# A streaming-encoder layer on 8 cores: order of the attention tiles, and which engine normalises the residual

## The chip, the cores and the metric

The kernel runs on the 8 cores of one Trainium2 chip, one batch element on each. The metric is the device time in microseconds (us) of the slowest core, the median of several runs. TensorE (PE) multiplies matrices, ScalarE (ACT) applies functions, VectorE (DVE) and GpSimd (POOL) do elementwise work, and SyncE (SP) issues DMA transfers.

## The reference

One layer, on x of 2048 tokens by 1024 channels per core:

- Mixer: `h = x @ w_in`, split into differential attention (4 heads, rotary, value width 128, softmax over all keys up to the own chunk of 64 tokens, `p0 - lam * p1`, then an RMS norm) and chunked attention (8 heads of width 64 over the own chunk and the 8 before, with a clipped relative-position bias). Both are concatenated and projected: `y = concat @ w_o`.
- `x = LN(alpha * x + y)`; `LN(v) = (v - mean) * rsqrt(var + eps) * g + b`
- Cross attention of 4 heads into 256 memory tokens, then `x = LN(alpha * x + y)` again.
- MLP: `square(relu(x @ w_up)) @ w_down`, width 4096, then `x = LN(alpha * x + y)`.

## The kernel before

Each core works alone. One list, `ORDER`, is built ahead of time, and every engine walks it and does its own part of each unit, in order. Semaphores tie the engines together: `ready` waits until TensorE has filled a PSUM slot, `emptied` waits until it has been read. Nothing is reordered at run time, so a unit that waits on one engine holds everything behind it on that engine.

The list has four parts.

1. Projections with the rotary turn.
2. Attention (`attention_order`). 144 differential units `("d", g, h, i)` (query block g of 256, head h, key block i of 256), then 112 chunk units `("c", G, hp, kt)` (query group G of 512, head pair hp, key tile kt of 128). Each has a score unit `A` and a values unit `V`. Scores go to two PSUM pairs in turn: `A m+2` and `A m+3` are listed ahead of `V m` and `V m+1`. ScalarE takes the exponential (line 987 differential, 993 chunk). A chunk tile near the query group first gets its bias from VectorE (line 1231); `BIASED` holds these. A tile at an edge of the band, or on the diagonal, is masked by a POOL memset (lines 664 and 668) between exponential and values; `MASKED` holds these. The differential groups run i = 0 .. g, so the masked tile closes the group; there `V` comes before the next scores if its number is even. The chunk groups run kt = 4G-4 .. 4G+3, and tiles from 4G-1 on have a bias.
   Between them stand fillers, each with a cost: the remaining projections, the products of the memory path, and in the chunk part the output projections `wo` of tokens 0 to 1023. `fill` takes the next one as soon as what is owed (a rate times `share(m)` for each values unit) covers 0.2 of its cost at the opening of a group, 1.2 elsewhere. POOL issues a weight piece right behind the unit that frees its buffer (line 631).
3. Cross attention (`cross_order`): for each G the scores `S`, softmax sums `z` and outputs `vo`, with the remaining `wo` and the transpositions `tr` around them. `z` is inverted by ScalarE (lines 1035, 1037) and applied by VectorE (line 1318). `vo` waits for `z` of all four heads.
4. The MLP: `up` (ScalarE relu, line 1043; VectorE square, line 1324) and `dn`. The first `up` units are in the cross part.

The first two norms. Behind each `wo` or `vo` VectorE adds the residual in place in `X[t]` (line 1292), which frees the PSUM pair, and takes the statistics (1140 to 1143). The unit `("ln", ln, G)` normalises four tiles: ScalarE makes the reciprocal deviation (1009, 1011), VectorE overwrites `X[t]` with the normalised value in float32 (1299), and ScalarE casts it to bfloat16 in `xn` (1016), which TensorE transposes in `tr` (869). The unit `("af", ln, t)` lets POOL multiply by the gain and add the shift in place (lines 637, 639); it waits for the cast. The next residual addition waits for it (`s_aff`). For tokens 0 to 511 both units stand in the chunk part.

Of the kernel before, what the change touches and what calls it, by code (L numbers as in the profile page):

```python
# [14 lines left out]
ALU = mybir.AluOpType  # L15
# [23 lines left out]
DIFF_UNITS = [("d", g, h, i) for p in range(4) for h in range(4) for g in DIFF_SEQ[2 * p:2 * p + 2] for i in range(g + 1)]  # L39


def chunk_kts(G):
    return list(range(max(0, 4 * G - 4), 4 * G + 4))
# [62 lines left out]
def fill_order():  # L106
# [10 lines left out]
    for G in range(2):  # L117
        behind = max(m for m in range(N_DIFF, len(ATT)) if ATT[m][1] == G) + 5
        wo = [(("wo", t), 3.5, behind) for t in range(4 * G, 4 * G + 4)]
        if G == 0:  # L120
            c += wo + [(("ln", 0, 0), 0.0, 0)] + [(("af", 0, t), 0.0, 0) for t in range(4)]
        else:
            c += wo[:2] + [(("tr", 0, 0, half), 1.0, 0) for half in range(2)] + wo[2:]
# [3 lines left out]
def attention_order():  # L127
# [49 lines left out]
    return o + [f[0] for f in fills[1]] + [("ln", 0, 1)] + [("af", 0, t) for t in range(4, 8)]  # L177


def cross_order():  # L180
    o = []

    def normal(ln, G):
        return [("ln", ln, G)] + [("af", ln, t) for t in range(4 * G, 4 * G + 4)]
# [18 lines left out]
    o += scores(0, wo[8:9], wo[9:12]) + values_around(0, turn(0, 1))  # L203
    o += scores(1, wo[12:13], normal(0, 2) + normal(1, 0) + wo[13:15]) + values_around(1, turn(0, 2)) + wo[15:16]
    o += scores(2, turn(1, 0), normal(0, 3) + normal(1, 1)) + values_around(2, turn(0, 3))
    o += scores(3, turn(1, 1) + ups[:1], normal(1, 2)) + values_around(3, turn(1, 2)) + normal(1, 3)
    return o + ups[1:] + turn(1, 3)
# [103 lines left out]
def build_program():  # L311
# [29 lines left out]
    with ExitStack() as st:  # L341
# [167 lines left out]
        s_rstd = [sem(f"ln_rstd{i}") for i in range(2)]  # L509
        s_xh = [sem(f"ln_unit{i}") for i in range(2)]  # L510
# [102 lines left out]
        def _(e):  # L613
# [19 lines left out]
            def affine(ln, t):  # L633
                e.wait_ge(s_xn[ln], t + 1)
# [50 lines left out]
        def _(e):  # L685
# [24 lines left out]
            for it in ORDER:  # L710
# [55 lines left out]
                elif k == "V":  # L766
# [9 lines left out]
                    if kind == "d":  # L776
                        for q2 in range(2):
                            for q in range(2):
# [3 lines left out]
                                for t in range(2):  # L782
                                    j = e.matmul(PS[4 + t][:, q * 129:(q + 1) * 129], p[:, t, c:c + 128],  # L783
                                                 VA[:, 2 * i + q2, h, 0:129], start=i == 0 and q2 == 0 and q == 0,
# [102 lines left out]
                elif k == "vo":  # L887
                    t = it[1]
                    G = t // 4
                    if t % 4 == 0:  # L890
                        emptied(e, *[("z", G, h) for h in range(4)])
# [4 lines left out]
                    for half in range(2):  # L896
                        j = chain(PS[b + half], [(PX[:, c, ts], VP[:, c, half * 512:(half + 1) * 512]) for c in range(8)])
# [25 lines left out]
        def _(e):  # L923
# [13 lines left out]
            for it in ORDER:  # L937
# [67 lines left out]
                elif k == "ln":  # L1005
# [6 lines left out]
                    if G:  # L1012
                        ready(e, ("tr", ln, G - 1, 1))
                    for i in range(4):
                        e.wait_ge(s_xh[ln], 4 * G + i + 1)
                        e.copy(xn[ln][i], X[4 * G + i]).then_inc(s_xn[ln], 1)  # L1016
# [416 lines left out]
```

## Time and profile before

| | us |
|---|---|
| Median of 3 runs (1265.47 to 1266.79) | 1266.07 |
| Profiled execution, its own time | 1267.16 |
| Its span on the slowest core | 1265.6 |
| Spans of the 8 cores | 1261.0 to 1265.6 |
| Busy: PE, DVE, ACT, POOL | 1068.8, 634.7, 471.0, 311.3 |

The profile shows one execution, on its slowest core. The busy times overlap, as the engines run side by side; the time is set by the chain of waits between them. A row of the timeline gives start, duration, engine, line and operation, and in brackets the idle time of the engine before it and who ended it. The granted clock (PEclk) is the share of 2.4 GHz that TensorE had; 0.5 is 1.2 GHz.

### The profile page before, as it was taken

The page shows a single profiled execution, that of the slowest core. Times are in us where ns is not written, and L with a number is a line of the kernel's source. Part 1 is how long each engine was busy: PE and PEld are TensorE (multiplying, and loading weights), DVE is VectorE, ACT ScalarE, POOL GpSimd, SP SyncE. Part 2 cuts the span into 40 slices and gives each one's busy share as a digit, 9 for nine tenths or more (in the row PEclk, how much of TensorE's full clock was granted, in tenths as well). Part 3 has the DMA queues.
Part 4 walks back from the last instruction along what each step waited for, and adds up shares of the span by engine and source line. Part 5 has one row for each costly group of instructions (what it writes and reads, how often), then busy time and mean ns, then how long its engine had stood idle before and what let it go on. Part 6 is the DMA issues. An engine that isn't in the chain of part 4 may idle for free.

```text
span 1265.6 us, 19235 instructions; the slowest of 8 cores (1261.0 to 1265.6 us)
## 1 busy us (share of the span) xinstructions
PE 1068.8 (84%) x6810; PEld 548.3 (43%) x6912; DVE 634.7 (50%) x953; ACT 471.0 (37%) x639; POOL 311.3 (25%) x252
## 2 busy tenths in 40 slices
PE   3999888889876674566898768999999999999994
PEld 1444554555653332233443434444444444444441
DVE  2445235364635644334476775883333333333897
ACT  3442655555654434344514254430022012002442
POOL 3446000000110003200503957850000000000577
PEclk9999999999989676667799789999999999999998
DMA  9905211020776620000300041214044040402122
GB/s 144 190 1 81 55 18 17 2 34 1 94 108 121 160 54 1 1 1 2 100 1 1 1 67 30 38 34 67 1 67 60 8 66 1 67 1 34 67 84 116
DMA packets 40811, 63.13 MB, mean 50 GB/s; under 512 B 2192, under 2 KB 28176, under 8 KB 40720
## 3 DMA queue, kind: packets, MB, share of 16 engines
q0 software_dynamic: 31760, 38.28, 21.0%
q1 hardware_dynamic: 8960, 23.63, 5.4%
q8 instruction: 59, 0.97, 0.3%
q14 instruction: 32, 0.26, 0.1%
HBM read 89.68 MB, written 8.39 MB: 77 GB/s over the span
## 4 chain that ended last, share of the span: by engine, by line
PE 71%; DVE 13%; issue 7%; ACT 6%; POOL 2%; DMA 1%; DVEq 1%; ACTq 0%; POOLq 0%
PE psall L696 61%; PE psall L783 3%; DVE arena L1299 2%; PE psall L755 2%; ACT arena L987 2%; ACT arena L993 2%; DVE psall L1231 2%; PE psall L763 1%; PE psall L702 1%; DVE arena L1292 1%; DMA arena<-x 1%; PE psall L795 1%; PE psall L869 1%; DVE arena L1140 1%; POOL arena L637 1%
## 5 line engine op out<-in xcount | busy, mean ns | idle before, releaser
L696 PE MATMUL psall<-arena 128*128 128x512 bf16 (+1 forms) x3738 | 843.3, 382 | 46.9 <-DVE arena L1318 8.6
L696 PEld LDWEIGHTS psall<-arena 128*128 128x128 bf16 x3840 | 375.8, 100 | 487.4 <-issue 86.6
L1043 ACT ACTIVATE arena<-psall 128x1024 f32<-128x1024 f32 x64 | 65.4, 1024 | 304.2 <-PE psall L696 294.7
L987 ACT ACTIVATE arena<-psall 128x1024 bf16<-128x1024 f32 (+1 forms) x144 | 131.4, 975 | 82.8 <-PE psall L755 82.7
L1324 DVE TENSOR_TENSOR arena<-arena 128x1024 bf16<-128x1024 f32 x64 | 99.8, 1569 | 109.3 <-ACT arena L1043 109.3
L993 ACT ACTIVATE arena<-psall 128x1024 bf16<-128x1024 f32 (+3 forms) x112 | 74.9, 702 | 89.1 <-DVE psall L1231 77.8
L637 POOL TENSOR_TENSOR arena<-arena 128x1024 f32<-128x1024 f32 x32 | 80.1, 2504 | 99.7 <-ACT arena L1016 99.7
L783 PE MATMUL psall<-arena 128*128 128x129 bf16 x1088 | 79.8, 223 | 20.3 <-POOL arena L664 9.6
L1349 DVE TENSOR_TENSOR arena<-arena,psall 128x1024 f32<-128x1024 f32 x47 | 57.3, 1219 | 71.1 <-PE psall L696 71.1
L783 PEld LDWEIGHTS psall<-arena 128*128 128x128 bf16 x1088 | 67.5, 99 | 40.4 <-issue 34.1
L639 POOL TENSOR_TENSOR arena<-arena 128x1024 f32<-128x1024 f32 x32 | 80.0, 2499 | 4.9 <-POOL arena L637 0.4
L763 PE MATMUL psall<-arena 64*128 64x512 bf16 (+3 forms) x224 | 42.0, 399 | 29.0 <-ACT arena L993 28.8
L702 PE MATMUL psall<-arena 128*128 128x128 bf16 x336 | 30.2, 237 | 36.9 <-DMA arena<-x 18.1
L1292 DVE SCALAR_TENSOR_TENSOR arena<-arena,psall 128x1024 f32<-128x1024 f32 x32 | 39.0, 1220 | 40.4 <-PE psall L696 40.4
L795 PE MATMUL psall<-arena 128*128 128x65 bf16 x560 | 36.9, 226 | 26.4 <-POOL arena L668 22.9
L755 PE MATMUL psall<-arena 64*128 64x256 bf16 (+1 forms) x576 | 46.7, 270 | 11.6 <-ACT arena L987 10.5
L1231 DVE TENSOR_TENSOR psall<-psall,arena 128x512 f32<-128x512 f32 (+1 forms) x76 | 42.3, 594 | 20.9 <-PE psall L763 20.1
L1299 DVE TENSOR_SCALAR arena<-arena 128x1024 f32<-128x1024 f32 x32 | 49.2, 1597 | 6.7 <-ACT arena L1011 6.7
L654 POOL TENSOR_TENSOR arena<-arena 128x512 bf16<-128x512 f32 x32 | 40.5, 1267 | 45.8 <-DVE arena L1173 45.7
L679 POOL TENSOR_TENSOR arena<-arena 128x1024 f32<-128x1024 f32 x15 | 39.7, 2649 | 47.6 <-ACT arena L1060 46.5
L631 POOL DMA_DIRECT2D arena<-w_down x8 | 6.1, 757 | 181.5 <-PE psall L696 181.5
L795 PEld LDWEIGHTS psall<-arena 128*128 128x128 bf16 x560 | 29.6, 118 | 42.2 <-issue 38.5
(115 smaller groups left out, 743.8 us busy)
## 6 DMA issues: line engine op xcount, KB each, us to landing
arena<-x SPq DMA_DIRECT2D x4, 2048.0 KB, 15.6
arena<-w_up POOLq DMA_DIRECT2D x8, 1024.0 KB, 13.1
arena<-w_down POOLq DMA_DIRECT2D x8, 1024.0 KB, 11.1
out<-arena SPq DMA_DIRECT2D x15, 512.0 KB, 2.6
arena<-w_in POOLq DMA_DIRECT2D x6, 1024.0 KB, 11.8
arena<-x POOLq DMA_DIRECT2D x16, 256.0 KB, 20.3
arena<-lnp SPq DMA_DIRECT2D x3, 1024.0 KB, 11.0
arena<-arena SPq DMA_DIRECT2D x32, 64.0 KB, 6.2
```

Of the source, the lines that this page charges most:

```text
L637: step(e.tensor_tensor(X[t], X[t], GB[ln][:, 0, :], ALU.mult))
L639: e.tensor_tensor(X[t], X[t], GB[ln][:, 1, :], ALU.add).then_inc(s_aff[ln], 1)
L696: i = e.matmul(out, lhs, rhs, start=n == 0, stop=n == len(pairs) - 1)
L755: j = e.matmul(PS[b + t][:, 256 * q:256 * q + 256 - a], QKT[rows, 4 + h, kt * 128:(kt + 1) * 128], QKT[rows, h, g * 256 + a:g * 256 + 256] ...
L783: j = e.matmul(PS[4 + t][:, q * 129:(q + 1) * 129], p[:, t, c:c + 128], VA[:, 2 * i + q2, h, 0:129], start=i == 0 and q2 == 0 and q == 0, ...
L795: j = e.matmul(PS[4 + t][:, (c0 + n) * 65:(c0 + n + 1) * 65], p[:, t, n * 128:(n + 1) * 128], VB[:, kt, 2 * hp + t, 0:65], start=opens(m) ...
L987: empties(e.activation(p[:, :, 0:w], pspair(b)[:, :, 0:w], AF.Exp, scale=0.125), it)
L993: empties(e.activation(p[:, :, 0:w], pspair(b)[:, :, 0:w], AF.Exp, scale=0.125), it)
L1043: empties(e.activation(rl[n % 2].rearrange("p (t n) -> p t n", t=2), pspair(b), AF.Relu), it)
L1231: e.tensor_tensor(pp, pp, BT[:, 2 * hp:2 * hp + 2, j0:j0 + wa], ALU.add).then_inc(s_bias, 1)
L1299: e.tensor_scalar(X[t], X[t], mv[:, ln, t, 0:1], rstd[:, ln, t:t + 1], ALU.subtract, ALU.mult).then_inc(s_xh[ln], 1)
L1324: e.tensor_tensor(HID[G][:, 2 * jj:2 * jj + 2, :], r2, r2, ALU.mult).then_inc(s_sq, 1)
```

## The change

1. In a differential group the masked tile i = g comes first, then 0 .. g-1. Accumulation starts at `opens(m)`, and the combination of both softmax parts is done at `closes(m)`.
2. `chunk_kts` alternates: 4G-4, 4G, 4G-3, 4G+1, 4G-2, 4G+2, 4G-1, 4G+3 (0, 3, 1, 2 for G = 0).
3. `("ln", ln, G)` on VectorE is now one small product for four tiles, `nmr = -mean * rstd`. The new unit `("xn", ln, t)` is one ScalarE activation, `X[t] * rstd + nmr` in bfloat16. The new unit `("xh", ln, t)` is the same activation in float32, in place. The affine of POOL waits for `xh`.
4. In the chunk part only `ln` and `xn` of tokens 0 to 511 remain (each `xn` has the cost 1.0 for the planner); `xh` and `af` of them, and the whole norm of tokens 512 to 1023, are in `cross_order`, where the order is written anew: `cast` (ln and xn) where the norm was, `affine` (xh and af) later.
5. `vo` takes channels 0 to 5 of its sum first and waits for the last head's `z` only ahead of channels 6 and 7. Two `up` units, not one, stand ahead of the last `z`.

```diff
-DIFF_UNITS = [("d", g, h, i) for p in range(4) for h in range(4) for g in DIFF_SEQ[2 * p:2 * p + 2] for i in range(g + 1)]
+DIFF_UNITS = [("d", g, h, i) for p in range(4) for h in range(4) for g in DIFF_SEQ[2 * p:2 * p + 2]
+              for i in [g] + list(range(g))]
 def chunk_kts(G):
-    return list(range(max(0, 4 * G - 4), 4 * G + 4))
+    if G == 0:
+        return [0, 3, 1, 2]
+    return [kt for n in range(4) for kt in (4 * G - 4 + n, 4 * G + n)]
...
-            c += wo + [(("ln", 0, 0), 0.0, 0)] + [(("af", 0, t), 0.0, 0) for t in range(4)]
+            c += wo + [(("ln", 0, 0), 0.0, 0)] + [(("xn", 0, t), 1.0, 0) for t in range(4)]
...
-    return o + [f[0] for f in fills[1]] + [("ln", 0, 1)] + [("af", 0, t) for t in range(4, 8)]
+    return o + [f[0] for f in fills[1]]
...
-    def normal(ln, G):
-        return [("ln", ln, G)] + [("af", ln, t) for t in range(4 * G, 4 * G + 4)]
+    def cast(ln, G):
+        return [("ln", ln, G)] + [("xn", ln, t) for t in range(4 * G, 4 * G + 4)]
+
+    def affine(ln, G):
+        return [(k, ln, t) for t in range(4 * G, 4 * G + 4) for k in ("xh", "af")]
...
-    o += scores(0, wo[8:9], wo[9:12]) + values_around(0, turn(0, 1))
-    o += scores(1, wo[12:13], normal(0, 2) + normal(1, 0) + wo[13:15]) + values_around(1, turn(0, 2)) + wo[15:16]
-    o += scores(2, turn(1, 0), normal(0, 3) + normal(1, 1)) + values_around(2, turn(0, 3))
-    o += scores(3, turn(1, 1) + ups[:1], normal(1, 2)) + values_around(3, turn(1, 2)) + normal(1, 3)
-    return o + ups[1:] + turn(1, 3)
+    o += affine(0, 0) + scores(0, wo[8:9], cast(0, 1) + wo[9:10] + affine(0, 1) + wo[10:12])
+    o += values_around(0, turn(0, 1))
+    o += scores(1, wo[12:13], cast(0, 2) + cast(1, 0) + wo[13:14] + affine(0, 2) + wo[14:15])
+    o += values_around(1, turn(0, 2)) + wo[15:16] + affine(1, 0)
+    o += scores(2, turn(1, 0), cast(0, 3) + cast(1, 1)) + values_around(2, turn(0, 3)) + affine(0, 3) + affine(1, 1)
+    o += scores(3, turn(1, 1) + ups[:2], cast(1, 2)) + values_around(3, turn(1, 2)) + cast(1, 3)
+    return o + ups[2:5] + affine(1, 2) + ups[5:] + turn(1, 3) + affine(1, 3)
...
             def affine(ln, t):
-                e.wait_ge(s_xn[ln], t + 1)
+                e.wait_ge(s_xh[ln], t + 1)
...
-                        emptied(e, *[("z", G, h) for h in range(4)])
+                        emptied(e, *[("z", G, h) for h in range(3)])
...
-                    for half in range(2):
-                        j = chain(PS[b + half], [(PX[:, c, ts], VP[:, c, half * 512:(half + 1) * 512]) for c in range(8)])
+                    for cs in (range(6), range(6, 8)):
+                        if t % 4 == 0 and cs[0] == 6:
+                            emptied(e, ("z", G, 3))
+                        for half in range(2):
+                            for c in cs:
+                                j = e.matmul(PS[b + half], PX[:, c, ts], VP[:, c, half * 512:(half + 1) * 512],
+                                             start=c == 0, stop=c == 7)
...
-                    if G:
-                        ready(e, ("tr", ln, G - 1, 1))
-                    for i in range(4):
-                        e.wait_ge(s_xh[ln], 4 * G + i + 1)
-                        e.copy(xn[ln][i], X[4 * G + i]).then_inc(s_xn[ln], 1)
+                elif k == "xn":
+                    ln, t = it[1:]
+                    e.wait_ge(s_rstd[ln], t // 4 + 1)
+                    e.wait_ge(s_nmr[ln], t // 4 + 1)
+                    if t >= 4 and t % 4 == 0:
+                        ready(e, ("tr", ln, t // 4 - 1, 1))
+                    e.activation(xn[ln][t % 4], X[t], AF.Identity, scale=rstd[:, ln, t:t + 1],
+                                 bias=nmr[:, ln, t:t + 1]).then_inc(s_xn[ln], 1)
+                elif k == "xh":
+                    ln, t = it[1:]
+                    e.wait_ge(s_xn[ln], t + 1)
+                    e.activation(X[t], X[t], AF.Identity, scale=rstd[:, ln, t:t + 1],
+                                 bias=nmr[:, ln, t:t + 1]).then_inc(s_xh[ln], 1)
...
-                    if i == g:
+                    if closes(m):
                         diff_combine(g, h)
...
-                    for t in range(4 * G, 4 * G + 4):
-                        e.tensor_scalar(X[t], X[t], mv[:, ln, t, 0:1], rstd[:, ln, t:t + 1], ALU.subtract,
-                                        ALU.mult).then_inc(s_xh[ln], 1)
+                    e.scalar_tensor_tensor(nmr[:, ln, 4 * G:4 * G + 4], mv[:, ln, 4 * G:4 * G + 4, 0], -1.0,
+                                           rstd[:, ln, 4 * G:4 * G + 4], ALU.mult, ALU.mult).then_inc(s_nmr[ln], 1)
```

## Rows read from the trace of the kernel before

**Rows 1.** The page's chain of waits: shares of the span by engine.

```profile
PE 71%; DVE 13%; issue 7%; ACT 6%; POOL 2%; DMA 1%; DVEq 1%; ACTq 0%; POOLq 0%
```

**Rows 2.** Stretches: length, busy us (x instructions) by engine, clock, DMA share, GB/s.

```profile
515.00:612.00 97.00, 67.04 (x566) 36.34 (x571) 42.15 (x79) 45.78 (x70) 4.07 (x28) 0.66 0.01 2
612.00:850.00 238.00, 211.49 (x1081) 101.73 (x1101) 167.38 (x181) 95.55 (x128) 143.47 (x60) 0.93 0.17 36
```

**Rows 3.** Waits of PE, 130 to 405: us in total, times, longest.

```profile
PE psall L783 <- POOL arena L664: 9.6, 6, 2.2
```

**Rows 4.** Timeline, 327 to 334: POOL's transfer and mask, PE's values products.

```profile
329.41 0.87 POOL L631 DMA_DIRECT2D arena<-w_mv  x1 [9.10 <-PE psall L696]
330.27 0.23 POOL L664 MEMSET arena<- 64x128 f32 x1
...
330.64 0.50 PE L783 MATMUL psall<-arena 128*128 128x129 bf16 x6 [1.78 <-POOL arena L664]
```

**Rows 5.** Timeline, 470 to 545: the norm inside the chunk part.

```profile
492.89 5.04 DVE L1299 TENSOR_SCALAR arena<-arena 128x1024 f32<-128x1024 f32 x4 [2.46 <-ACT arena L1011]
...
495.04 2.34 POOL L637 TENSOR_TENSOR arena<-arena 128x1024 f32<-128x1024 f32 x1 [13.39 <-ACT arena L1016]
...
514.70 0.61 PE L795 MATMUL psall<-arena 128*128 128x65 bf16 x6 [21.65 <-POOL arena L668]
```

**Rows 6.** Groups by shape, ACT, 405 to 612: busy, mean ns, idle before.

```profile
L993 ACT ACTIVATE arena<-psall 128x1024 bf16<-128x1024 f32 x28 | 28.7, 1025 | 55.9 <-DVE psall L1231 55.9
L993 ACT ACTIVATE arena<-psall 128x768 bf16<-128x768 f32 x28 | 22.6, 807 | 2.6 <-PE psall L763 2.5
L993 ACT ACTIVATE arena<-psall 128x512 bf16<-128x512 f32 x28 | 16.7, 597 | 21.9 <-DVE psall L1231 21.9
L993 ACT ACTIVATE arena<-psall 128x256 bf16<-128x256 f32 x28 | 10.7, 381 | 8.7 <-PE psall L763 8.7
```

**Rows 7.** Timeline, 545 to 640: one round of a head pair without filler.

```profile
597.23 1.30 DVE L1231 TENSOR_TENSOR psall<-psall,arena 128x512 f32<-128x512 f32 x2
...
598.02 1.72 ACT L993 ACTIVATE arena<-psall 128x1024 bf16<-128x1024 f32 x2 [1.44 <-DVE psall L1231]
...
599.19 0.40 PE L763 MATMUL psall<-arena 64*128 64x256 bf16 x2 [0.87 <-ACT arena L993]
599.69 1.03 DVE L1231 TENSOR_TENSOR psall<-psall,arena 128x512 f32<-128x512 f32 x2 [1.17 <-PE psall L763]
...
605.65 1.30 DVE L1231 TENSOR_TENSOR psall<-psall,arena 128x512 f32<-128x512 f32 x2 [1.72 <-PE psall L763]
```

**Rows 8.** Timeline of PE, 604 to 850: products, idle spans and what ended them.

```profile
652.95 39.66 PE L696 MATMUL psall<-arena 128*128 128x512 bf16 x180
700.00 1.87 PE L869 MATMUL psall<-arena 128*128 128x128 bf16 x16 [7.39 <-DVE arena L1292]
702.95 1.87 PE L869 MATMUL psall<-arena 128*128 128x128 bf16 x16 [1.08 <-DVE arena L1292]
706.18 27.12 PE L696 MATMUL psall<-arena 128*128 128x512 bf16 x115 [1.36 <-DVE arena L1292]
...
740.69 8.57 PE L696 MATMUL psall<-arena 128*128 128x512 bf16 x32 [5.17 <-DVE arena L1318]
...
757.93 23.39 PE L696 MATMUL psall<-arena 128*128 128x512 bf16 x99 [6.89 <-DVE arena L1292]
...
790.43 8.75 PE L696 MATMUL psall<-arena 128*128 128x512 bf16 x32 [3.43 <-DVE arena L1318]
```

**Rows 9.** Timelines of DVE and ACT, 604 to 850: norms, and a transposition's evacuation.

```profile
689.33 9.29 DVE L1299 TENSOR_SCALAR arena<-arena 128x1024 f32<-128x1024 f32 x4 [1.74 <-ACT arena L1011]
...
701.97 2.79 ACT L1025 ACTIVATE arena<-psall,arena 128x512 bf16<-128x512 bf16 x4 [2.22 <-PE psall L869]
```

**Rows 10.** Groups by shape: ACT from 1150 on, POOL from 612 to 850.

```profile
L1057 ACT ACTIVATE arena<-arena 128x1024 f32<-128x1024 f32 x8 | 9.9, 1240 | 0.7
...
L637 POOL TENSOR_TENSOR arena<-arena 128x1024 f32<-128x1024 f32 x28 | 70.8, 2528 | 86.3 <-ACT arena L1016 86.3
```

More of the change, by code:

```diff
@@ L509, in build_program @@
         s_rstd = [sem(f"ln_rstd{i}") for i in range(2)]
+        s_nmr = [sem(f"ln_shift{i}") for i in range(2)]
         s_xh = [sem(f"ln_unit{i}") for i in range(2)]
@@ L783, in _ @@
                                     j = e.matmul(PS[4 + t][:, q * 129:(q + 1) * 129], p[:, t, c:c + 128],
-                                                 VA[:, 2 * i + q2, h, 0:129], start=i == 0 and q2 == 0 and q == 0,
+                                                 VA[:, 2 * i + q2, h, 0:129], start=opens(m) and q2 == 0 and q == 0,
                                                  stop=False, skip_group_check=True)
```

## The prediction

> **What bounds the kernel now.** I read the chain of waits first. TensorE holds 71% of it, VectorE 13% [rows 1]. The stretches say where TensorE is not full [rows 2]. Cross attention (612 to 850) has 211.5 of 238 us busy at 0.93. The later part of the chunk attention (515 to 612) has 67 of 97 at 0.66. The MLP behind both is touched by nothing of the change. I then asked, stretch by stretch, for whom TensorE waited. Three places answer to the diff.
>
> (a) Differential part: 9.6 us in 6 waits for a POOL memset, the diagonal mask [rows 3]. The timeline shows why [rows 4]. The mask takes 0.23 us, but the queue first issues a weight transfer (0.87 us) that a filler product has just released, so the values of the *closing* tile start 1.78 us late.
>
> (b) Chunk part at 493: VectorE normalises four token tiles (5.04 us), POOL then runs eight affine operations (2.34 us the first) with the next masks queued behind them, and TensorE idles 21.65 us [rows 5].
>
> (c) Cross attention: six idle spans before TensorE, 7.39, 1.08, 1.36, 5.17, 6.89 and 3.43 us, 25.3 together [rows 8]. Four are released by line 1292, the residual addition that frees a PSUM pair. It is late because eight `tensor_scalar` of two norms precede it on VectorE, four of them alone 9.29 us [rows 9]. The other two are released by line 1318, the last head's softmax scaling, for which `vo` waits whole.
>
> **Step 1, diagonal tile first in the differential groups.** Nothing is added: the same tiles, masks and fillers. The planner counts each differential tile as 1.0 and looks only at group ends, so the fillers keep their places. The closing tile no longer needs POOL. Its exponential is 1.02 instead of 0.81 us wide, but that stands under the filler product ahead of it, as the 0.87 us issue began only when that was done, so no new wait. Following each weight piece's releasing unit in the old order to the next values tile, one opening tile gets the transfer ahead of its mask (group (2,3), after `qk 15,3`), a transposition of 0.6 us covering it: I give back 0.8. 9.6 − 0.8 = **−8.8 us**. Ends: 0 (every wait turns up at the opening tile) to −9.6.
>
> **Step 2, no affine in the chunk part.** The 21.65 goes; so does the VectorE work that stood in it. What is late next is the exponential of the following tiles. Behind it now come four `xn` of ScalarE: float32 with a scale and a bias from memory, priced by the same form in the final norm, 1.24 us [rows 10], five in all with the two small ones. ScalarE's exponentials there take 1.02, 0.81, 0.60 and 0.38 us for the four widths [rows 6], 5.6 per head pair in a period of 8.42 [rows 7], so most of the five fits into gaps; 1.5 is left on the path. **−20.1 us**, ends −15 and −22.
>
> **Step 3, key tiles alternating.** Two PSUM pairs carry the scores in turn. Now pairs of tiles are (512b, 384b), (256b, 128b), (128, 256), (384, 512b), b with bias, and one round takes 8.42 us: 597.23 to 605.65 [rows 7]. A biased step in a slot is the exponential, 0.15 until the next score product starts (1.02 after 598.02, against 599.19), 0.50 until VectorE starts on a 256-wide tile (599.69) and 0.79 until the next exponential (597.23 to 598.02). For a 384-wide tile I take 0.60 and for a 512-wide one 0.72 in place of 0.50, estimates from the 0.40 us of the 256-wide product. Afterwards the second slot has four biased tiles in line. Exponentials there start: 512-wide at 0; 384-wide at 1.02 + 0.15 + 0.60 + 0.79 = 2.56; 256-wide at 2.56 + 0.81 + 0.15 + 0.50 + 0.79 = 4.81; 128-wide only at 7.0, as ScalarE is in the first slot's 512-wide tile from 5.98 (its own chain: 4.18 + the values products until 4.75 + 0.72 + 0.51 for a bias 128 wide); the next 512-wide at 7.0 + 0.38 + 0.15 + 0.72 + 0.79 = 9.04. So a round without filler costs 0.62 more, though the widths of each pair now sum to 640. Rounds with an output projection (16 products) hide one pair either way; I count them equal. Three to four rounds without filler: **+2 us**. Ends: +10 (all 16 rounds) and −10 (the even pairs take a third of what these waits cost; unbiased exponentials then cover VectorE's bias).
>
> **Step 4, cross attention.** VectorE loses seven groups of norms (28 operations; four took 9.29 and, alone, 5.04) and gets a tiny product per group. ScalarE gets `xn` at 1.24 and 32 `xh`, also 1.24, 4.96 a group; POOL gets four more tiles, 5.06 each [rows 10]. The four waits on line 1292 (16.7 us) go: nothing then stands before the residual additions. The two `vo` waits (8.6) shrink by 12 products that need only three heads, 12 x 0.22 = 2.6 each, to 2.6 and 0.8: −25.3 + 3.4 = −21.9. TensorE also ran slow behind each idle span: 115, 32, 99 and 32 products at 0.236, 0.268, 0.236 and 0.273 against 0.220 each [rows 8], 6.6 us over; I take 5.5 back. One new wait: ahead of `S(3,0)` ScalarE has a transposition's evacuation (2.79 [rows 9]), then eight `xh`, 9.9 us, and the casts of two groups before that leave it some 2.5 us behind, while TensorE has two transpositions (half of 1.87 each at the full clock), two `vo` and one score tile of 16 products at 0.22: 1.9 + 7.0 + 3.5 = 12.4 us. 12.7 + 2.5 − 12.4: +2.7 (rounded). In all **−24.7 us**. Ends −12 and −32.
>
> Cover of POOL: its affines now start with the cross part. Twenty tiles stand before `vo 15`'s residual addition: 20 x 5.06 = 101 us, where the addition comes about 172 us in (196 before, less 26, plus one `up` of 3.5 moved ahead). So POOL is covered by 70 us. Behind the two shifted `ups` squares and `relu` have four PSUM pairs of slack, 13.8 us against at most 5 + 2.8 of extra ScalarE work: 0, and 4.96 for a group that falls outside it. Weight pieces 17 to 19 are issued by POOL at `wo 15` and `tr(0,3,1)`, with fewer affines ahead of them than now: 0.
>
> The sum against the profiled execution: 1267.16 − 8.8 − 20.1 + 2 − 24.7 = 1215.6. That execution (span 1265.6 and 1.6 around it) lies 1.1 above the median of the runs, 1266.07. Forecast **1214 us**.
>
> **Two rules of the skill.** The profile prices the norm at 1.26 us on VectorE (5.04 for four) and 1.24 on ScalarE. The Trainium skill, "ScalarE: Activation LUTs", Rules for kernel authors, says to use VectorE and not ScalarE for multiply and add. By that rule the change goes the wrong way and ScalarE would be the queue that TensorE meets: the first rival. The rows speak for it only once, at `S(3,0)`. The profile also shows four norms at 5.04 us, where POOL joins half way [rows 5], and at 9.29, where it has the norm before in hand [rows 9]. The Trainium skill, "SBUF — State Buffer", SBUF: two separate sides, says that only VectorE and GpSimd lock each other out there and ScalarE never waits; by it the two forms of row agree, and `xh` costs the same beside POOL.
>
> **Rivals.** *ScalarE is the new queue.* Each of eight `xh` groups stands ahead of an exponential or evacuation that TensorE wants; a product tile (3.5 us) covers the rest: 8 x (4.96 − 3.5) = 12, in place of my 2.7, some products at the slow clock again: 1226. For it: ScalarE works in order, and groups of eight are placed ahead of `S`. Against: 95.6 us busy in 238 [rows 2]. Chance 0.15.
> *The bias chain rules every round.* 16 x 0.62 = 10 in place of 2, and chunk products stay at the 0.66 clock: 1223. For: four biased tiles in one slot. Against: fillers cover it. 0.10.
> *The even pairs help.* Step 3 is −8: 1204. For: score products wait for ScalarE's line 993, 0.87 us in the row at 599.19. 0.12.
> *POOL holds the residual additions.* In the cross part a tile's affine, now beside ScalarE's float32 reads and writes of neighbouring tiles, takes longer than 172/20 = 8.6 us; `vo 12` to `vo 15` then wait. From 11.2 us a tile the kernel is slower than before; at 12.5 it ends 78 us later, at 1292. For: 32 tiles on one queue in 230 us. Against: 5.06 a tile is the mean of 28, many of them beside VectorE's norms. Slower by any cause, this the clearest: 0.04.
> *The stall of 21.65 only moves, and (c) with it* (the work removed from the one engine is wanted at the same moment from another): within 0.2% of before, 1265, 0.02.
> My own forecast has 0.57 and, alone, 1207 to 1221.
>
> Range: the own one, widened to the even pairs below and to ScalarE's queue above: 1202 to 1229. Faster by over 0.2% (2.5 us, what a measurement can tell from no change): 0.94; within it 0.02; slower 0.04.
>
> **What would show it.** Step 1: waits of line 783 on the memset near zero. Step 2: no idle span over 5 us between 430 and 600, POOL without affines there, `xn` near 1.24. Step 3: round period without filler near 9.1; 8.4 or less, and the step was wrong. Step 4: no wait on line 1292 above 1.5 us; a wait of 2 to 3 us before `vo 8`, under 1 before `vo 12`, one near 2.7 on an exponential at `S(3,0)`; the stretch from the first `S` to the end of `tr(1,3)` 25 us shorter; the MLP part as long as before. Residual additions waiting for line 639, or a chunk part longer than 185 us from its first score tile, would make the forecast wrong.

## The result, and the profile after

The changed kernel takes 1230.78 us (median; its runs 1229.89 to 1231.26) against 1266.07: a ratio of 0.972, 95% interval 0.9703 to 0.9737. The gain is 35 us where 52 were forecast, and the time lies 1.8 us above the range. One further run (1389 us), and some in the comparisons below, had some cores at a lower granted clock and are left out throughout.

The first look is at where the time went, by stretches that can be cut at the same instructions in both traces. The table gives the median over the eight cores (for the first differential tile: its start). One core alone misleads here: the slowest one, core 4, spent 276.8 us in the differential part before, 3 more than the median.

| from ... to | before | after | change | forecast |
|---|---|---|---|---|
| start ... first differential exponential | 127.6 | 127.1 | -0.5 | 0 |
| ... first chunk exponential | 273.8 | 267.9 | -5.9 | -8.8 (step 1) |
| ... first exponential of cross attention | 214.6 | 205.2 | **-9.4** | -18.1 (steps 2, 3) |
| ... third group of `up` | 218.8 | 200.6 | -18.2 | -24.7 (step 4) |
| ... end | 428.4 | 425.9 | -2.5 | 0 |
| span | 1263.6 | 1226.8 | -36.9 | -51.6 |

The last mark but one is set by ScalarE and not by TensorE. TensorE starts on the third group of `up` at 795.76 (core 4), but its `relu` stands behind four `xh` and begins at 802.39:

```profile
797.86 4.64 ACT L1038 ACTIVATE arena<-arena 128x1024 f32<-128x1024 f32 x4
```

Cut one `relu` later, the fourth stretch is 222.2 us before and 201.6 after, and the last 425.0 in both. So the -2.5 of the last row belongs to step 4, and the MLP is as long as before, as forecast.

The chain of waits of after, which answers to [rows 1], shows little: ScalarE rose from 6 to 8% of it.

```profile
PE 71%; DVE 12%; ACT 8%; issue 7%; DMA 1%; DVEq 0%; POOL 0%; ACTq 0%; POOLq 0%
```

The stretches say more (columns as in [rows 2]: length; busy and instructions of PE, PE loads, DVE, ACT, POOL; clock, DMA share, GB/s):

```profile
500.00:596.00 96.00, 64.80 (x528) 34.35 (x529) 41.21 (x75) 47.08 (x70) 5.18 (x30) 0.66 0.02 6
596.00:830.00 234.00, 224.56 (x1187) 107.18 (x1187) 142.10 (x165) 137.44 (x164) 158.10 (x66) 0.98 0.20 35
```

Cross attention is nearly full now: 9.4 us idle of 234 instead of 26.5 of 238, at 0.98 of the clock instead of 0.93. The later chunk part is what it was, 31 us idle in 96 at 0.66.

TensorE's waits in the differential part (us in total, times, longest), against [rows 3]:

```profile
PE psall L793 <- DVE arena L1154: 11.6, 8, 2.3
...
PE psall L793 <- POOL arena L674: 2.0, 2, 1.6
```

The memset went from 9.6 to 2.0. The wait for VectorE's combination (line 1154, before 1131) was smaller before:

```profile
PE psall L783 <- DVE arena L1131: 7.8, 6, 1.8
```

The chunk part and the cross part, same columns:

```profile
PE psall L773 <- ACT arena L1008: 40.2, 50, 3.6
```

```profile
PE psall L911 <- DVE arena L1340: 3.7, 3, 1.5
PE psall L706 <- ACT arena L1055: 2.2, 1, 2.2
PE psall L911 <- DVE arena L1315: 1.8, 2, 1.1
PE psall L879 <- ACT arena L1033: 1.7, 3, 0.7
```

The first row, of 400 to 620, holds the main finding: chunk *score* products (line 773) wait 40.2 us for the exponential that empties their slot. The kernel before has this row too:

```profile
PE psall L763 <- ACT arena L993: 28.8, 42, 2.3
```

So the stall of 21.65 us is gone, and 11.4 us of new waiting has come.

### The profile page after: what moved, and what is told of

The parts are those of the page before. It is cut to its first block, busy times and chain, and to the rows that moved or that the text cites. A ratio compares the mean times of both kernels' runs of the same rounds, so it can differ in the third digit from the quotient of the medians.

```text
span 1228.3 us, 19412 instructions; the slowest of 8 cores (1223.0 to 1228.3 us)
## 1 busy us (share of the span) xinstructions
PE 1074.0 (87%) x6912; PEld 545.1 (44%) x6912; DVE 601.7 (49%) x929; ACT 510.1 (42%) x671; POOL 312.8 (25%) x252
## 4 chain that ended last, share of the span: by engine, by line
PE 71%; DVE 12%; ACT 8%; issue 7%; DMA 1%; DVEq 0%; POOL 0%; ACTq 0%; POOLq 0%
PE psall L706 58%; PE psall L793 3%; ACT arena L1008 3%; PE psall L911 2%; DVE psall L1254 2%; ACT arena L1002 2%; PE psall L773 2%; PE psall L765 2%; PE psall L712 1%; DVE arena L1315 1%; DMA arena<-x 1%; DVE arena L1294 1%; ACT arena L1033 1%; PE psall L879 1%; DVE arena L1163 1%
## 5 line engine op out<-in xcount | busy, mean ns | idle before, releaser
L706 PE MATMUL psall<-arena 128*128 128x512 bf16 (+1 forms) x3584 | 800.0, 382 | 23.5 <-DVE arena L1241 7.6
L706 PEld LDWEIGHTS psall<-arena 128*128 128x128 bf16 x3584 | 350.1, 100 | 441.9 <-issue 71.4
L1066 ACT ACTIVATE arena<-psall 128x1024 f32<-128x1024 f32 x64 | 65.2, 1023 | 297.8 <-PE psall L706 297.2
L1346 DVE TENSOR_TENSOR arena<-arena 128x1024 bf16<-128x1024 f32 x64 | 108.7, 1711 | 109.0 <-ACT arena L1066 108.9
L647 POOL TENSOR_TENSOR arena<-arena 128x1024 f32<-128x1024 f32 x32 | 82.2, 2570 | 63.7 <-ACT arena L1038 63.6
L793 PE MATMUL psall<-arena 128*128 128x129 bf16 x1088 | 79.3, 223 | 15.7 <-DVE arena L1154 11.6
L793 PEld LDWEIGHTS psall<-arena 128*128 128x128 bf16 x1088 | 66.9, 99 | 34.8 <-issue 28.3
L649 POOL TENSOR_TENSOR arena<-arena 128x1024 f32<-128x1024 f32 x32 | 79.8, 2494 | 4.9 <-POOL arena L647 0.4
L911 PE MATMUL psall<-arena 128*128 128x512 bf16 x256 | 56.9, 379 | 5.5 <-DVE arena L1340 3.7
L689 POOL TENSOR_TENSOR arena<-arena 128x1024 f32<-128x1024 f32 x15 | 41.0, 2736 | 48.0 <-ACT arena L1083 46.9
L664 POOL TENSOR_TENSOR arena<-arena 128x512 bf16<-128x512 f32 x32 | 40.5, 1266 | 45.1 <-DVE arena L1196 45.0
L678 POOL MEMSET arena<- 64x64 f32 x48 | 6.9, 144 | 165.7 <-ACT arena L1008 165.7
L1340 DVE TENSOR_TENSOR arena<-arena,psall 128x1024 bf16<-128x1024 bf16 x16 | 19.5, 1217 | 51.5 <-ACT psall L1060 51.5
## 6 DMA issues: line engine op xcount, KB each, us to landing
arena<-x SPq DMA_DIRECT2D x4, 2048.0 KB, 15.7
arena<-x POOLq DMA_DIRECT2D x16, 256.0 KB, 19.2
```

What stands on the lines that cost most here:

```text
L647: step(e.tensor_tensor(X[t], X[t], GB[ln][:, 0, :], ALU.mult))
L649: e.tensor_tensor(X[t], X[t], GB[ln][:, 1, :], ALU.add).then_inc(s_aff[ln], 1)
L706: i = e.matmul(out, lhs, rhs, start=n == 0, stop=n == len(pairs) - 1)
L911: j = e.matmul(PS[b + half], PX[:, c, ts], VP[:, c, half * 512:(half + 1) * 512], start=c == 0, stop=c == 7)
L1066: empties(e.activation(rl[n % 2].rearrange("p (t n) -> p t n", t=2), pspair(b), AF.Relu), it)
L1346: e.tensor_tensor(HID[G][:, 2 * jj:2 * jj + 2, :], r2, r2, ALU.mult).then_inc(s_sq, 1)
```

## Experiments

Times are medians. The kernel before took about 1269 us on the chips of e1, e2, e5, e8 and of x1, x2, x3, e7; about 1266 on that of a0, e9, e10, e11; 1266.2 (one run) beside y1, y3, e3, e4 and 1267.4 (one run) beside y2, y4. The changed kernel itself hardly moves with the chip (1230.8; 1231.2 as a0, below), so differences under 3 us between chips are not read from times but from the chunk part in the traces: "chunk" is the table's third stretch, median over the cores, 205.2 us in the changed kernel.

### Is it the order of the tiles?

**e1**, the changed kernel with the old tiles:

```diff
-    return [kt for n in range(4) for kt in (4 * G - 4 + n, 4 * G + n)]
+    return list(range(max(0, 4 * G - 4), 4 * G + 4))
```

> The changed kernel with the key tiles of a head pair in the old, ascending order; all else as changed. Landmarks on one core show the chunk part 8.5 us shorter than before where 18.1 was forecast: the 21.65 us stall is gone, and 13.5 us turned up in the rounds of query groups 1 to 3. Theory ORDER: most of that is the alternation, because a score tile with bias now follows every output projection, and its bias stands on VectorE behind the residual addition and statistics. Then this kernel takes 1221 to 1223 us, and the rounds of group 1 go back from 14.4, 16.2, 14.5 to about 13.9, 12.4, 13.7. Rival CAST: the rounds grew because four float32 casts with scale and bias stand in ScalarE's queue between the exponentials; the alternation costs only 0.6 us in each of four rounds without filler. Then 1228 us.

Measured 1216.11 us, ratio 0.9576 (0.9561 to 0.9591), chunk 191.8 against 205.2: the changed kernel loses 13.4 us there. Not all of it is the order of the tiles. The planner goes by the widths, so a few fillers change their place with the tiles, and the second round of the first group takes 10.7 us here against 12.1. e11 below has the old tiles too, but one filler (`vp` 1, 2, 1) where the changed kernel has it, and takes 12.1. So 1.4 of the 13.4 us are a filler's place.

**e2**, the kernel before with the new tiles and nothing else:

> The kernel before with the key tiles alternating as in the change, nothing else. Theory ORDER: the rounds of query groups 1 to 3 lose the same 8 us or so here, 1273 to 1276. Rival CAST: 1267 to 1269, the 0.6 us in the rounds without filler.

Measured 1281.54, ratio 1.009 (1.0072 to 1.0108), chunk 227.9 against 214.6. The same 12 to 13 us, without any other part of the change: 8.9 in rounds with a filler, 3.1 in the round that holds the norm's stall.

**e5**, the changed kernel whose four `xn` of the chunk part cover 8 of 1024 columns (the rest of the cast is left out):

> The changed kernel, where the four bfloat16 casts of tokens 0 to 511 in the chunk part handle 8 of 1024 columns (that part of the computation is left out), so they take some 0.2 us in place of 1.24. Theory ORDER, with 13.5 us of new round time of which 9 are the alternation: 4 us come back at most, 1227 to 1228. Rival CAST: 8 us or more, 1223 or below. My forecast had 1.5 us for them, which would give 1229.5.

Measured 1230.24, chunk 205.3. ScalarE's casts, 1.24 us each (a row of them follows), cost nothing there.

```profile
491.30 1.24 ACT L1033 ACTIVATE arena<-arena 128x1024 bf16<-128x1024 f32 x1
```

### Where the casts stand

**e8** places `ln` and `xn` behind `wo 4` and `wo 5`, with old tiles; **e11** gives `xn` the planner's cost 0 in e1, so that the four stand together:

```diff
-[(("xn", 0, t), 1.0, 0) for t in range(4)]
+[(("xn", 0, t), 0.0, 0) for t in range(4)]
```

> The changed kernel with the old tile order and the four casts of tokens 0 to 511 placed right behind the output projections 4 and 5 (two behind each), where ScalarE idles 5 to 6 us. Theory ORDER: the first kernel of this set less what the casts cost between exponentials, 1218 to 1220, the best of all. Rival CAST: 1221 to 1223, since the alternation is worth only 2.5.

> The old tile order, everything else as changed, with the planner's cost of the four casts at 0 and not 1.0: they stand together at one place (after the values of tile 189) and the transpositions of tokens 0 to 511 one place earlier. If spreading the casts matters, this is 2 to 4 us slower than the old order with the cost of 1.0; if ScalarE has room for four in a row (5 us), it is the same within 1 us.

e8: 1224.94, ratio 0.9642 (0.9623 to 0.9661), chunk 197.3 against 191.8 of e1. e11: 1223.29, ratio 0.9661 (0.9646 to 0.9677), chunk 197.5. Both lose 7 to 9 us on e1, 5.5 and 5.7 of it in the chunk part, against what I expected of e8; 1.4 of these are the filler in the first group. Casts that are free when spread one by one are not free in a row: in e11 the round that holds all four took 12.8 us instead of 9.3, with a wait of 3.1 us for the exponential behind them (waits of TensorE, 480 to 500, core 6):

```profile
PE psall L770 <- ACT arena L1005: 7.0, 8, 3.1
```

### VectorE's queue?

In the changed kernel a biased tile's addition often stands behind a residual and its statistics. **e10** does both for `wo 0` to `wo 7` two biased tiles later; **e9** does the same in e1; **a0** is the changed kernel again.

```diff
                     if ln == 0 and t < 8:
+                        pending.append([it, 2])
```

> The changed kernel, unaltered, so that it and the next three share one chip. Ratio to the kernel before 0.972 again. The kernels with the old tile order and without stood at 0.9576 and 0.972 on two chips, where the landmarks of the profiles differ by 13 us (0.0103) only; here the gap to the old order shows whether it is 13 us or 18.

> The changed kernel (alternating tiles), where VectorE takes the statistics behind an output projection of the chunk part only after two more biased score tiles (1.6 us of work moved behind them). Theory QUEUE: the alternation costs because a tile with bias is in every pair, so the one that follows a projection waits behind the residual and its statistics; then the longest rounds shrink, the one of 16.2 us to about 14.6, and the kernel gains 5 to 9 us. Rival SLOT: the cost is the chain of four biased tiles in one PSUM pair, whatever else VectorE does; then within 1 us of the changed kernel.

> The same late statistics with the old tile order. Theory QUEUE: the gain is smaller than in the alternating kernel, as only the rounds whose pair behind the projection has a bias profit: 1 to 4 us below the kernel with the old order, which would be the fastest so far. Rival SLOT: no gain in either, or the same in both.

a0: 1231.23. e10: 1230.43, chunk 205.7, nothing gained. The round of `wo 1` shrank from 16.1 to 12.7 us (median of the cores), and later rounds grew: that of `wo 3` from 16.9 to 17.6, that of `wo 4` from 14.2 to 15.5, the first without filler in G = 3 from 9.0 to 10.0. e9: 1213.82, chunk 188.1 against 191.8 of e1; by times on two chips unclear. So QUEUE has no steady price: nothing here, a gain of 3.7 us of chunk part in e9, and in y2, below, a loss.

### Is it the bias at all, or the slot?

**x1** and **x2** leave VectorE's additions out (76 of them; the texts below have the number wrong), with the new and with the old tiles:

```diff
-BIASED = [m for m in range(N_DIFF, len(ATT)) if chunk_geom(ATT[m][1], ATT[m][3])[0] < 256]
+BIASED = []
```

> The changed kernel without VectorE's bias additions (the chunk scores go to the exponential as they are; 68 additions are left out, everything else as in the changed kernel). BIAS theory (the alternating order is slow because the biased tiles' path score, VectorE addition, exponential is met in more slots, by whatever queue): without additions the order no longer matters, so this kernel and its twin in the old tile order lie within 3 us of each other, both near 1205 to 1212. WIDTH theory (the order is slow by itself: every pair of tiles now sums to 640 columns, and the masked tiles lie alone in one slot): the alternating one stays 10 to 14 us behind its twin.

> The changed kernel with the old order of the chunk key tiles and without VectorE's bias additions (left out). BIAS theory: 1205 to 1212, equal to the alternating twin within 3 us. WIDTH theory: 1202 to 1206, the alternating twin 10 to 14 us slower.

x1: 1196.04, chunk 171.2. x2: 1190.14, chunk 165.4. Both are faster than any time I had given. Neither theory has it whole: 6 us of the loss stay without any bias, 8 need it. What the 6 us are stays open; the waits below differ by 3.9. The score products' waits in 400 to 620, x1 and then x2 (with the bias 40.2 in the changed kernel, and 29.6 in e1):

```profile
PE psall L773 <- ACT arena L1008: 16.5, 36, 0.8
```

```profile
PE psall L770 <- ACT arena L1005: 12.6, 29, 0.7
```

**x3** keeps a narrow and a wide tile in each pair but shares the biased ones between the slots:

```diff
+    return [4 * G + n for n in (-4, 0, 1, -3, -2, 2, 3, -1)]
```

> The changed kernel with another order of the chunk key tiles of G = 1 to 3: 4G-4, 4G, 4G+1, 4G-3, 4G-2, 4G+2, 4G+3, 4G-1. Each pair still holds one narrow and one wide tile (640 columns, or 640), but the biased tiles are shared between the two PSUM slots (128, 384b, 384, 128b in the first; 512b, 256, 256b, 512b in the second) where the changed kernel has all four of one slot biased. SLOT theory (four biased tiles in line in one slot set the round): a good half of the 13 us comes back, 1220 to 1225. QUEUE theory (a biased tile behind an output projection waits for residual and statistics on VectorE, whichever slot it is in): 1228 to 1232.

1236.75, chunk 211.3. SLOT, the chain of my step 3, falls: with two biased tiles per slot instead of four it is not faster but slower.

### The pairs

**y1** alternates light and heavy *pairs* and keeps the tiles of each pair together; **y3** has the pairs of the changed kernel with the wide tile first:

```diff
+    return [4 * G + n for n in (-4, -3, 0, 1, -2, -1, 2, 3)]
```

```diff
+    return [4 * G + n for n in (0, -4, 1, -3, 2, -2, -1, 3)]
```

> The changed kernel with the key tiles of G = 1 to 3 in the order 4G-4, 4G-3, 4G, 4G+1, 4G-2, 4G-1, 4G+2, 4G+3: the pairs are those of before (128 and 256; 512b and 384b; 384 and 512b; 256b and 128b), only their sequence changes; a filler product stands behind the pair 4G, 4G+1. PAIR theory (the loss comes from a wide biased tile paired with a narrow one, where neither exponential nor values products cover the bias): no such pair is left, so nearly all 13 us come back, 1215 to 1220. If any departure from biased tiles last costs (the wide biased tile 4G now stands behind the narrowest pair): 1224 to 1232.

> The changed kernel with the pairs of the changed order, but the wide tile of each first: 4G, 4G-4, 4G+1, 4G-3, 4G+2, 4G-2, 4G-1, 4G+3. PAIR theory: the same pairs, but the narrow tile's score product no longer precedes the biased one's, and its exponential can run behind the wide one's; the wide tile's path begins 0.1 to 0.4 us earlier while its values come first too: no better than the changed kernel, 1229 to 1237. If only the place in the pair counts: below 1225.

y1: **1212.35**, chunk 187.4: 18 us better than the changed kernel with the same fillers beside the same rounds, and better than expected. y3: 1240.02, chunk 214.8, 10 us worse and outside both ranges; score products wait 16.0 us there for tile 4G+2, against 7.2 in the changed kernel. (My texts for these runs speak of waits before *values* products; line 773 is the score product. The waits are those of the next pair's scores for this pair's exponentials.) Sorted by the tile whose exponential ended the wait, core 4 of each, G = 1 to 3, the sums in us are:

| | before | changed | e1 | y1 |
|---|---|---|---|---|
| 4G-2 | 0 | 5.3 | 0 | 3.3 |
| 4G-1, biased | 0 | 7.1 | 0.3 | 9.9 |
| 4G, biased | 19.3 | 15.1 | 18.9 | 1.8 |
| 4G+1, biased | 3.8 | 1.2 | 3.9 | 0.8 |
| 4G+2, biased | 1.5 | 7.2 | 2.1 | 3.7 |
| 4G-4 and 4G+3 | 0.5 | 1.1 | 1.8 | 1.7 |
| all tiles | 25.0 | 37.0 | 26.9 | 21.3 |

The table has two readings. Between changed and y1, tile 4G (512 columns with a bias) has most of the difference: 13.3 of 15.7 us. Between e1 and changed it has none: the waits for 4G and 4G+1 are 6.4 us shorter in the changed kernel, and those for 4G-2, 4G-1 and 4G+2 17.2 longer. How a product hides a bias or fails to, the round of `wo 1` shows, where it shows most. Columns: start, duration, engine, line, operation, and idle time before it with its releaser. The changed kernel, core 6:

```profile
443.82 1.22 DVE L1315 SCALAR_TENSOR_TENSOR arena<-arena,psall 128x1024 f32<-128x1024 f32 x1 [6.33 <-PE psall L706]
...
445.82 0.68 DVE L1164 BATCH_NORM_STATS2 arena<-arena 128x6 f32<-128x512 f32 x1
...
446.73 0.68 DVE L1254 TENSOR_TENSOR psall<-psall,arena 128x512 f32<-128x512 f32 x1
...
447.50 1.51 ACT L1008 ACTIVATE arena<-psall 128x1024 bf16<-128x1024 f32 x2 [2.91 <-DVE psall L1254]
...
448.67 0.34 PE L773 MATMUL psall<-arena 64*128 64x384 bf16 x2 [3.64 <-ACT arena L1008]
448.94 2.08 PE L706 MATMUL psall<-arena 128*128 128x512 bf16 x6
```

Pair (4G-4, 4G) has been issued. In the list come the scores of pair (4G-3, 4G+1), then `wo 1`, then values. VectorE does the residual and statistics of `wo 0` first (443.82 to 446.81), then the bias of tile 4G, then the exponential runs until 448.5, and only then may the second score of the next pair (384 columns) enter the slot. `wo 1`, 3.6 us of ready work as y1 runs it, stands *behind* that score product: TensorE idles 3.64 us next to work that needs nothing. The same place in y1, core 6:

```profile
444.17 0.83 PE L773 MATMUL psall<-arena 64*128 64x512 bf16 x4 [0.23 <-ACT arena L1008]
...
444.93 3.63 PE L706 MATMUL psall<-arena 128*128 128x512 bf16 x16
445.13 0.68 DVE L1164 BATCH_NORM_STATS2 arena<-arena 128x6 f32<-128x512 f32 x1
...
447.07 1.29 DVE L1254 TENSOR_TENSOR psall<-psall,arena 128x512 f32<-128x512 f32 x2
447.85 1.73 ACT L1008 ACTIVATE arena<-psall 128x1024 bf16<-128x1024 f32 x2 [3.33 <-DVE psall L1254]
```

The first pair (128 and 256) has no bias, so both wide biased scores follow after 0.23 us, and `wo 1` covers statistics, both additions and nearly all of the first exponential. The round takes 11.1 us instead of 16.1. The filler hides the bias only of the pair issued just ahead of it. All seven rounds with `wo 1` to `wo 7` agree: nothing waits there for the biased tiles of that pair (4G-1 before and in e1, 4G+1 in the changed kernel, 4G and 4G+1 in y1), while 4G, in another pair, costs 15.0, 14.7 and 9.9 us of waits before, in e1 and in the changed kernel, and 0 in y1.

This explains y1. It does not explain the whole loss of the changed kernel against e1. There the 3.64 us of `wo 1` stand alone: in the other six rounds tile 4G costs 0.9 to 1.1 us, half of the 2.0 to 2.3 that it costs in e1. And e10 took 3.4 us out of this round and gained nothing. What is new in the changed kernel are many small waits for 4G-2, 4G-1 and 4G+2, whose pairs join a narrow and a wide tile; that the pairing causes them fits x3 and y3, which keep such pairs and are slower still, but is argued and not shown. A direct test, `wo` listed one score product earlier in the changed kernel, was not run.

**y2** is y1 with the late statistics of e9; **y4** has the first group in the old order 0, 1, 2, 3 as well.

> The pairs in sequence (4G-4, 4G-3), (4G, 4G+1), (4G-2, 4G-1), (4G+2, 4G+3), and residual addition and statistics of wo 0 to 7 on VectorE two biased tiles later. With the pairs covering the bias, the late statistics are worth what they were with the old tile order (2.3 us there): 1209 to 1211. If the delay only moves, as in the narrow and wide pairs (0.8): 1211 to 1213.

> The same with the first query group in the old order 0, 1, 2, 3. In the old order that group took 31.9 us of a trace against 33.3 in the new one, its second round 10.7 against 12.1: 1.4 us less than the kernel without this edit, 1207 to 1210. If the 1.4 us is taken up by the transfer of the next projection: no difference.

1216.6 and 1216.43, chunk 190.7 in both against 187.4, so both are slower than y1: with the filler over them the statistics are best left where they are. In y4 the second round of the first group gains its 1.4 us (10.7 against 12.1), and the groups behind give it back. y1 is the fastest version run, 18 us below the changed kernel and 54 below the one before.

### The other steps

**e3** has the masked differential tile last again (`for i in range(g + 1)`); **e4** lets `vo` wait for `z` of four heads (`range(4)`); **e7** keeps the new order but normalises on VectorE (`tensor_scalar`, cast on ScalarE, no `xh`).

> The changed kernel with the masked tile of a differential group last again. By step 1 of the forecast: +8.8 (8 to 10), so 1238 to 1241, the waits of the values products for the POOL memset back in the differential part. A rival (the wait was covered by something else that moved): within 3 us of the changed kernel.

> The changed kernel in which the first vo of each group waits for the softmax sums of all four heads before its first product. By step 4: 12 products of 0.22 us less cover at each of four groups, at most 2.6 each where the sum comes late; two such places were in the trace of before, so +3 to +6, 1234 to 1237. A rival (the new order alone had already made the sums early): within 2 us.

> The order of the changed kernel, its affine placed later and its tiles alternating, but the normalisation on VectorE as before (tensor_scalar in place, ScalarE only casts, no xh). If step 4's gain comes from the engine (VectorE relieved of 28 norms): residual additions wait again behind norms, TensorE for line 1292 at several places of the cross part, cross part 10 to 17 us longer than in the changed kernel, 1242 to 1250 in all. If it comes from the new order alone: 1230 to 1234.

e3: 1235.69, +4.9 and between the two forecasts, the differential part 273.7 us against 267.9, and the row of [rows 3] is back:

```profile
PE psall L792 <- POOL arena L673: 9.7, 6, 2.2
PE psall L792 <- DVE arena L1153: 7.9, 6, 1.8
```

e4: 1231.0 to 1233.8, spans +1.4 in the median: the split is worth 1 to 3 us, not 3 to 6. Its waits of `vo` for `z`:

```profile
PE psall L911 <- DVE arena L1340: 8.6, 2, 5.2
```

e7: 1256.12, ratio 0.9874 (0.9806 to 0.9943) where the changed kernel has 0.972. Spans are 24 us longer, more than I expected, and the cross part to the third group of `up` takes 220.0 us, nearly what it took before (218.8) and not 200.6. The residual additions are late again:

```profile
PE psall L879 <- DVE arena L1309: 8.5, 2, 7.4
PE psall L911 <- DVE arena L1309: 7.8, 2, 6.4
PE psall L706 <- ACT arena L1060: 5.9, 2, 3.6
```

So the cross part's gain comes from the engine, not from the new order.

## Why the prediction was wrong, point by point

**Step 1: -8.8, measured -5.9.** The mask's wait fell by 7.6, as worked out, but 3.8 of it turned up at the wait for the combination of the group before: [rows 4] had the closing tile at 330.64 waiting 1.78 for the mask; now values products start at 331.72 (core 0) behind 2.34 of waiting for line 1154. With the mask out of the way the next group's values reach the PSUM pair sooner, and VectorE has not read it yet. The lower end, 0, allowed for waits that turn up elsewhere, but the term had nothing for this one: its 0.8 was for a transfer ahead of a mask. Where the other 2.1 us of the gain come from is open; smaller waits for exponentials fell too.

**Step 2: -20.1, measured -22.8** (before against e1). The stall of [rows 5] is gone with nothing in its place. The 1.5 us for the casts was too much: e5 shows 0 for the four together.

**Step 3: +2, measured +13.4**, of which 1.4 are the filler's place. This is the step that failed, at the sentence "Rounds with an output projection (16 products) hide one pair either way; I count them equal." The rounds without filler came out near the forecast of 0.62 more: 9.0 us against 8.5, and the last one, to its last values product, 9.9 against 9.0. A third one, which holds three casts, took 9.9 against 9.3 in e1. I had followed two slots and two engines for those and then stopped. The rounds with a filler carry the rest, some 11 of the 13.4 us against e1 (8.9 of 13.3 in e2 against before): in e1 and in the changed kernel that of `wo 1` took 12.4 and 16.1 us, that of `wo 3` 14.8 and 16.9, that of the transpositions 13.5 and 15.9. "Hides one pair" held, but whether that pair is the one with the long path was never asked. Of the rivals, *the bias chain rules every round* had the sign and nearly the size (16 x 0.62), by a mechanism that x3 refutes: the price stands in the rounds with a filler and up to 3.7 us at a time. My upper bound of +10 came from multiplying the small number and was no bound. *The even pairs help* fell.

**Step 4: -24.7, measured -20.7** (-18.2 and the -2.5 behind it). Idle time fell by 16.8 (26.2 to 9.4 of core 4) where I had 19.2. The waits that I priced came near their price: 2.2 at `S(3,0)` (2.7 forecast), 2.2 before `vo 8` (2.6) and 1.5 before `vo 12`, where I had said under 1. Missing were two small ones: residual additions 1.8, and casts that `tr` waits for, 1.7. The products got 1.4 us (core 4) to 4.3 us (core 6) faster, not 5.5. ScalarE at `S(3,0)`:

```profile
725.92 9.16 ACT L1038 ACTIVATE arena<-arena 128x1024 f32<-128x1024 f32 x8
734.97 1.92 ACT L1055 ACTIVATE arena<-psall 128x1024 bf16<-128x1024 f32 x2
```

Eight `xh` in 9.16 us (9.9 forecast), then the exponential that TensorE waits 2.2 for: *ScalarE is the new queue* is true here and in the 1.7 us of casts, 3.9 us in all and not 12; the late `relu` above costs TensorE nothing. *POOL holds the residual additions* fell: its two operations took 2528 [rows 10] and 2513 ns (line 639) before and take 2577 and 2498 beside ScalarE.

```profile
L647 POOL TENSOR_TENSOR arena<-arena 128x1024 f32<-128x1024 f32 x31 | 79.9, 2577 | 63.7 <-ACT arena L1038 63.6
L649 POOL TENSOR_TENSOR arena<-arena 128x1024 f32<-128x1024 f32 x31 | 77.4, 2498 | 4.8 <-POOL arena L647 0.4
```

The `xh` group itself (ACT, 596 to 830) costs the same in this part, where POOL works beside it, as the form did alone (1240 ns in [rows 10]). VectorE's norm had 5.04 and 9.29 us for four:

```profile
L1038 ACT ACTIVATE arena<-arena 128x1024 f32<-128x1024 f32 x30 | 34.7, 1236 | 0.0
```

The Trainium skill, "SBUF — State Buffer", SBUF: two separate sides, says that VectorE and GpSimd alone can lock each other out there and that ScalarE never waits. For ScalarE the trace agrees, with 1236 ns beside POOL and 1240 alone. The rule of the Trainium skill, "ScalarE: Activation LUTs", Rules for kernel authors, to leave multiply and add to VectorE, is the one that e7 follows, and e7's spans are 24 us longer: at equal price per tile it matters which engine's queue releases TensorE.

**The sum.** Misses of 2.9, 8.7 (11.4 too little for step 3, 2.7 too little gain for step 2) and 4.0, less 0.5 at the start, are 15.1 us, where spans differ by 14.7 (medians of stretches do not add up to medians of spans). That the time lies only 1.8 us above the range owes something to luck: 2.7 us more from step 2 hid part of the others. The forecast's own 7 us to either side, and the range widened to 1229 by the rivals, did not hold them, since it took the four terms as if their errors were apart, and gave step 3 +2 with a ceiling that no filled round had been worked out for.

## What to carry to other kernels

A product that fills TensorE hides latency only for what stands ahead of it in the list and does not block it. In y1 the pair just before a filler is the one with the long path and the pair before that the one without, and that was worth 18 us here. When an order is permuted, work out the round *with* the filler, and see which fillers the planner moves: here most of the loss stood in such rounds. A wait that is taken out of one round may come back in others, as in e10, so the sum over the part counts. And when a wait goes, look up who else releases the same instruction: half of the mask's 7.6 us went to the next in line.

## What the hardware did that I had not expected

The same round of the same tiles with the same output projection (the first of G = 3) took 15.18 us in the kernel before and 12.63 in e1 (stretches of core 6, columns as above):

```profile
558.54:573.72 15.18, 10.96 (x78) 5.18 (x76) 6.61 (x12) 5.40 (x8) 0.58 (x4) 0.72 0.00 1
```

```profile
538.50:551.13 12.63, 8.21 (x77) 4.62 (x76) 7.49 (x15) 5.30 (x8) 0.58 (x4) 0.91 0.01 1
```

Idle time is 4.2 and 4.4 us; the whole difference is busy time at a granted clock of 0.72 and of 0.91. The clock goes between its two levels within a round, and how much of the round meets 1.2 and how much 2.4 GHz was worth 2.7 us here. Differences of one round between two kernels therefore say little by themselves; sums over the whole part say more, and even a sum of waits can mislead: the row of line 773 is 44.7 us in e10 and 40.2 in the changed kernel, with chunk parts of 205.7 and 205.2. Second, before took 1266 to 1270 us on different chips, while the changed kernel took 1230.8 and 1231.2 on two: ratios taken on different chips differ by some 0.3% for that reason.
